# A hybrid attention and pooling layer on eight cores: a new order of loads and tiles in the front, a written-out end, and 70 identity matmuls between the first transposes

## The chip, the cores and the metric

One Trainium2 chip, the same program on its eight cores, each with an eighth of the sequence. The metric is the device time of the slowest core in microseconds (us). On each core five engines work beside each other: PE (TensorE, matmuls and transposes), DVE (VectorE), ACT (ScalarE), POOL (GpSimd) and SP (SyncE, which here only issues transfers). They are tied together by semaphores, written by hand.

## The reference

```python
x <- x + RMSNorm_post( W_out [ attn_out * silu(g_a) ; pool_out * silu(g_p) ] )
[q | k | v | g_a | u_p | g_p] = RMSNorm_pre(x) @ W_in        # 1024 -> 2304
# attention: 8 query heads, 2 key heads of 64; blocks of 128 queries see 384 keys
s = where(|i-j| <= 128 and in range, q.k/8 + rel_bias[bucket(j-i)], -1e30)
p = exp(s - m) / (sum exp(s - m) + exp(sink - m));  o = p @ v
# pooling: four groups of 128 channels, windows 2, 4, 8, 16
y = centred_mean(u, w) - u;  y = (y @ pool_w[g]) * pool_scale
```

x is 16384 x 1024, float32. A core gets 2048 tokens and 128 more on each side.

## The kernel before

The 2304 tokens of a core are 18 x tiles of 128 tokens, the 2048 of its own four segments of 512. The whole program is one list of steps, ORDER, built by `make_order`; each engine walks through the same list and does its part of each step, so the list sets what stands in a row on every engine. The steps by their names:

- `xq`, `xr`, `xs`, `xt` e: sum of squares of x tile e (ACT), its inverse root (POOL), the scaled bf16 tile (DVE for tiles 0 to 9, POOL for 10 to 17; two buffers `xb`), and eight transposes on PE into a bank of PSUM with DVE's copy into `hT`.
- `cast` j: piece j of W_in to bf16 times the norm's gain. Pieces 0 and 1 are k and v, 2 to 5 q, 6 to 9 u, 10 to 13 the attention gate ga, 14 to 17 the pooling gate gp; half of each on ACT, half on POOL. `wout` w: one of eight pieces of W_out (POOL).
- `k`, `v`, `q`, `u`, `ga`, `gp`: the projections, groups of eight matmuls of 128 x 512 over the 1024 inputs (`uh` is the halo of u). ACT empties k, v, q and u; `gate` is silu on ACT and DVE.
- `qk` b,c: the scores of block b for the two heads of pair c (64 pairs in all), DVE adds the bias table `B` and finds the maximum (L858), ACT makes the exponentials (L795) into `P`. `pt` turns P on PE, `dt` by a transposing transfer that SP issues; `pv` is P times V, four or more pairs later; `on` normalises, `ot` turns the result and multiplies it with the gate.
- `wa`, `yt`, `post`, `pp`: the pooling sums (POOL), the difference, the map and the gate.
- `oh` t,half: the output projection of token tile t (eight matmuls), ACT takes the squares, `sr` the inverse root (POOL), `of` scales (DVE), `rs` adds x (POOL) and SP stores.

The order ahead of the first pair is written out by hand. From then on the loop puts one pair and beside it WORK = 1.6 groups from the list `todo`. The end, with the groups left over, came from a short loop. A PE step waits for a free bank of the ring of five.

SP issues the loads. LOADS is the list of those that go through six slots, in order of use, and the load that is six later is issued when a slot's tile has been used. The first EARLY = 6 weight pieces don't use slots: they land in the output buffers and in W_out's place. The two halves of the bias table are read back from a scratch array in DRAM, where ACT writes it after a small matmul (L591); those two reads stood right behind the first six x tiles and six weight pieces. Small masks were loaded from SP at cast 6.

Of the kernel before, what the change touches and what calls it, by code (L numbers as in the profile page):

```python
# [14 lines left out]
D = 1024  # L15
# [15 lines left out]
RING_HT = 12  # L31

# [35 lines left out]
def make_order():  # L68
# [81 lines left out]
    def finish(fresh):  # L150

        put(*[("of", t) for t in fresh])
        put(*[("rs", t) for t in norms])
        norms[:] = fresh

    mark = 0
    for i, pair in enumerate(pairs):
# [7 lines left out]
        soon.clear()  # L165
        for p in pairs:
# [10 lines left out]
        put(*[("xr", e) for e in x_turn])  # L177
# [9 lines left out]
        put(*[("xs", e) for e in x_turn])  # L187
# [32 lines left out]
    last = [[("pv",) + pairs[-2]], [("pt",) + pairs[-1]], [("pv",) + pairs[-1], ("on", 15)], [("ot", 15)]]  # L220
    while todo or sums or norms:
        mark = len(order)
        fresh, sums = sums, []
        if last:
            put(*last.pop(0))
        put(*[("sr", t) for t in fresh])
        if len(todo) > 2 or not last:
            group()
        finish(fresh)
# [77 lines left out]
for tok_ in ORDER:  # L307
    if tok_[0] in ("k", "v", "q", "u", "uh", "ga", "gp", "post", "oh", "xt", "ot", "pt"):
# [18 lines left out]

XS_BY = {e: ("dve" if e < 10 else "pool") for e in range(18)}
# [14 lines left out]
EARLY = 6  # L343
# [49 lines left out]
dve_zero  dve_xb dve_hT dve_gate dve_uh dve_sc dve_pT dve_res dve_rden dve_on dve_cat dve_yT dve_post dve_out dve_rc  # L393
# [4 lines left out]
def build_nc():  # L398
# [68 lines left out]
    identf = tb[:, 0:128]  # L467
    yT = sb("yT", [128, 4, SEG_TOK], BF16)
# [636 lines left out]
```

## Time and profile before

| | |
|---|---|
| median of three runs | 322.93 us (322.51 to 325.11) |
| the profiled execution | 323.96 us |
| spans of its cores | 314.2 to 322.2 us |
| mean granted clock of PE | 0.938 (core 0) to 0.959 |
| busy on core 0: PE, DVE, ACT, POOL | 262.2, 180.3, 176.0, 147.0 us |
| moved by transfers | 52.22 MB, mean 162 GB/s |

Times are counted from the start of core 0's span, the longest. An idle time is the one just before an instruction, with the releaser behind the arrow. The granted clock is 1.00 at full speed and 0.50 at the lower level. The busy share of the whole span (81% for PE) mixes a front in which PE mostly waits with a long middle in which it hardly does, so the stretches have to be looked at one by one.

### The profile page before, as it was taken

The page shows a single profiled execution, that of the slowest core. Times are in us where ns is not written, and L with a number is a line of the kernel's source. Part 1 is how long each engine was busy: PE and PEld are TensorE (multiplying, and loading weights), DVE is VectorE, ACT ScalarE, POOL GpSimd, SP SyncE. Part 2 cuts the span into 40 slices and gives each one's busy share as a digit, 9 for nine tenths or more (in the row PEclk, how much of TensorE's full clock was granted, in tenths as well). Part 3 has the DMA queues.
Part 4 walks back from the last instruction along what each step waited for, and adds up shares of the span by engine and source line. Part 5 has one row for each costly group of instructions (what it writes and reads, how often), then busy time and mean ns, then how long its engine had stood idle before and what let it go on. Part 6 is the DMA issues. An engine that isn't in the chain of part 4 may idle for free.

```text
span 322.2 us, 7359 instructions; the slowest of 8 cores (314.2 to 322.2 us)
## 1 busy us (share of the span) xinstructions
PE 262.2 (81%) x1938; PEld 137.0 (43%) x1970; DVE 180.3 (56%) x450; ACT 176.0 (55%) x453; POOL 147.0 (46%) x202
## 2 busy tenths in 40 slices
PE   0475986169999993998799998989999999977871
PEld 0134343125644441344356755555454444432530
DVE  0250066333547784384775775777665577764654
ACT  3534366236676653376566635957557675643420
POOL 2361133170266748249550374883315673334353
PEclk9998796569999997799999999999999999997998
DMA  5799925952335978217998164499879328553123
GB/s 172 246 330 259 305 71 106 339 180 71 127 133 167 260 212 191 85 29 210 214 241 213 27 165 90 119 253 226 128 193 176 66 39 210 131 106 133 47 83 130
DMA packets 55050, 52.22 MB, mean 162 GB/s; under 512 B 40506, under 2 KB 43068, under 8 KB 55012
## 3 DMA queue, kind: packets, MB, share of 16 engines
q1 hardware_dynamic: 54608, 51.68, 61.6%
q8 instruction: 17, 0.28, 0.4%
q14 instruction: 21, 0.17, 0.2%
q10 hardware_dynamic: 404, 0.09, 0.2%
HBM read 33.92 MB, written 8.40 MB: 131 GB/s over the span
## 4 chain that ended last, share of the span: by engine, by line
PE 59%; issue 10%; POOL 8%; DMA 7%; DVE 6%; ACT 5%; SPq 1%; ACTq 1%; DVEq 0%; POOLq 0%
PE ring L645 26%; PE ring L722 13%; PE sS L669 4%; PE ob L692 4%; DMA sb_slots<-x_ext 3%; PE ring L624 3%; PE ring L633 3%; DMA sb_upT<-onehot 2%; DMA sb_PT<-sb_P 2%; POOL sb_rstd L938 2%; ACT sb_P L795 2%; POOL sb_os L1039 1%; POOL sb_xb L955 1%; PE ring L614 1%; PE ring L679 1%
## 5 line engine op out<-in xcount | busy, mean ns | idle before, releaser
L645 PE MATMUL ring<-sb_hT,sb_Win_b 128*128 128x512 bf16 (+4 forms) x625 | 121.3, 343 | 13.6 <-DVE sb_hT L824 9.1
L795 ACT ACTIVATE sb_P<-sb_sc,sb_nm 128x385 bf16<-128x385 f32 x128 | 77.8, 609 | 53.4 <-DVE sb_nm L858 42.7
L858 DVE CUSTOM_DVE_ANT_0 sb_sc<-sS,sb_B 128x385 f32<-128x385 f32 x128 | 66.3, 555 | 64.9 <-PE sS L669 52.1
L645 PEld LDWEIGHTS ring<-sb_hT,sb_Win_b 128*128 128x128 bf16 x640 | 56.6, 99 | 60.9 <-issue 18.2
L722 PE MATMUL ring<-sb_Wout_b,sb_G 128*128 128x512 bf16 x244 | 61.2, 394 | 12.1 <-POOL sb_Wout_b L950 5.3
L1039 POOL TENSOR_TENSOR sb_os<-sb_os,sb_slots 128x1024 f32<-128x1024 f32 (+1 forms) x16 | 35.5, 2221 | 15.3 <-DVE sb_os L907 15.3
L722 PEld LDWEIGHTS ring<-sb_Wout_b,sb_G 128*128 128x128 bf16 x256 | 24.3, 101 | 38.3 <-issue 15.7
L801 ACT ACTIVATE sb_junk<-ring 128x512 bf16<-128x512 f32 x32 | 18.9, 592 | 28.0 <-PE ring L722 28.0
L1006 POOL TENSOR_TENSOR sb_ta<-sb_upT 128x527 f32<-128x527 f32 x16 | 17.0, 1063 | 31.5 <-DVE sb_upT L839 13.7
L817 DVE TENSOR_SCALAR sb_xb<-sb_slots,sb_rstd 128x1024 bf16<-128x1024 f32 x10 | 9.2, 924 | 35.6 <-POOL sb_rstd L938 34.5
L907 DVE SCALAR_TENSOR_TENSOR sb_os<-ring,sb_rstd,sb_gpost 128x512 f32<-128x512 f32 x32 | 22.5, 745 | 10.0 <-POOL sb_rstd L944 9.9
L936 POOL TENSOR_SCALAR sb_r<-sb_ms 128x1 f32<-128x1 f32 x18 | 4.4, 245 | 49.5 <-ACT sb_junk L742 49.0
L669 PE MATMUL sS<-sb_kT,sb_qT 64*128 64x384 bf16 x128 | 25.2, 337 | 0.4 <-DVE sb_nm L858 0.2
L742 ACT ACTIVATE sb_junk<-sb_slots 128x1024 bf16<-128x1024 f32 x18 | 18.9, 1052 | 10.0 <-DMA sb_slots<-x_ext 9.1
L692 PE MATMUL ob<-sb_v,sb_PT 128*128 128x64 bf16 x384 | 22.0, 195 | 2.6 <-DVE sb_onorm L881 1.2
L795 ACT ACTIVATION_READ_ACCUMULATOR sb_P<-sb_sc,sb_nm 128x1 f32 x128 | 24.0, 187 | 0.0
L942 POOL TENSOR_SCALAR sb_r<-sb_ms 128x1 f32<-128x1 f32 x16 | 4.8, 300 | 41.3 <-ACT sb_junk L801 40.9
L774 ACT ACTIVATE sb_tt<-ring 128x512 f32<-128x512 f32 x32 | 18.5, 588 | 8.3 <-PE ring L645 8.3
L834 DVE SCALAR_TENSOR_TENSOR sb_G<-sb_tt,ring 128x512 bf16<-128x512 f32 x32 | 21.4, 683 | 0.0
L614 PE MATMUL ring<-sb_ident,sb_xb 128*128 128x128 bf16 x144 | 13.4, 248 | 9.2 <-DVE sb_xb L817 6.5
L692 PEld LDWEIGHTS ob<-sb_v,sb_PT 128*128 128x128 bf16 x384 | 14.9, 98 | 13.5 <-issue 13.0
L768 ACT ACTIVATE sb_qT<-ring 128x512 bf16<-128x512 f32 x16 | 9.5, 594 | 16.5 <-PE ring L645 16.4
(80 smaller groups left out, 301.1 us busy)
## 6 DMA issues: line engine op xcount, KB each, us to landing
sb_slots<-x_ext SPq DMA_DIRECT2D x34, 512.0 KB, 4.9
y<-sb_os SPq DMA_DIRECT2D x14, 512.0 KB, 5.0
sb_slots<-w_in SPq DMA_DIRECT2D x12, 512.0 KB, 9.2
sb_slots<-w_out SPq DMA_DIRECT2D x8, 512.0 KB, 3.9
sb_Wout_b<-w_in SPq DMA_DIRECT2D x4, 512.0 KB, 13.8
sb_B<-tab_scr SPq DMA_DIRECT2D x2, 768.0 KB, 14.1
sb_os<-w_in SPq DMA_DIRECT2D x2, 512.0 KB, 12.7
y<-sb_os SPq DMA_DIRECT2D x4, 256.0 KB, 2.1
```

Of the source, the lines that this page charges most:

```text
L645: m = pe.matmul(bank(tok)[:, off:off + m_], lhsT=Win_b[:, dk, wcol:wcol + 128], rhs=hT[:, dk, col:col + m_], start=(dk == 0), stop=(dk == 7))
L669: m = pe.matmul(sS[:, g, 1 - g:385 - g], lhsT=qT[s % 2][64 * g:64 * g + 64, c, (b % 4) * 128:(b % 4 + 1) * 128], rhs=kT[64 * g:64 * g + 64 ...
L692: m = pe.matmul(ob[:, h * 64:(h + 1) * 64], lhsT=PT[:, (n - 1) % NPT, 3 * g + j, :], rhs=v[:, b + j, 64 * g:64 * g + 64], start=(j == 0), ...
L722: m = pe.matmul(bank(tok), lhsT=lhs, rhs=Wout_b[:, ek, half * 512:(half + 1) * 512], start=(ek == 0), stop=(ek == 7))
L742: act.activation(out=junk[:], in_=slot(("xs", e)), func=AF.Square, scale=1.0 / 32.0, accum_out=ms[:, e:e + 1]).then_inc(sig["act_sq"], 1)
L774: act.activation(out=tt[:, (n - 1) % 2, :], in_=bank(tok), func=AF.Tanh, scale=0.5).then_inc(sig["act_tanh"], 1)
L795: act.activation(out=P[:, (n - 1) % 3, 31 + 385 * g:416 + 385 * g], in_=sc[:, g, :], func=AF.Exp, bias=nm[:, g:g + 1], scale=-1.0, accum_o ...
L801: act.activation(out=junk[:, 0:512], in_=bank(tok), func=AF.Square, scale=1.0 / 32.0, accum_out=ms2[:, t, half:half + 1]).then_inc(sig["ac ...
L834: dve.scalar_tensor_tensor(out=G[s % 2][:, c + (4 if which == "gp" else 0), :], in0=tt[:, (n - 1) % 2, :], scalar=1.0, in1=bank(tok[1:]), ...
L858: dve.tensor_tensor_reduce(out=sc[:, g, :], in0=sS[:, g, 0:385], in1=B[:, 4 * g + c, ::-1], scale=-1.0, scalar=3e38, op0=ALU.add, op1=ALU. ...
L907: dve.scalar_tensor_tensor(out=os_[:, t % 2, cols], in0=bank(("oh", t, half)), scalar=rstd2[:, t:t + 1], in1=gpost[:, cols], op0=ALU.mult, ...
L1039: pool.tensor_tensor(out=os_[:, t % 2, 0:n], in0=os_[:, t % 2, 0:n], in1=slot(tok)[:, 0:n], op=ALU.add).then_inc(sig["pool_res"], 1)
```

## The change

In the front, x tiles 6 to 9 with their turns, k1, v1 and the first q group of segment 1 are now ahead of the first pair. The squares of x tiles 1, 3 and 5 go to DVE. u's four weight pieces (6 to 9) land in the gate buffers G, which are free then, so EARLY is 10 and the slots serve x 6 to 9 directly; SP reads the bias table after x tile 3's slot is free, and u's pieces behind it. The masks are issued by ACT. Between the first turns stand 70 matmuls of the identity with itself, into a bank that is not used yet. In the loop, CASTS and RESERVE are changed, the first `oh` waits until all `wout` steps have been placed and then for each W_out piece by itself, and near the end `of` steps go behind the next pair's scores. The end is a list written out by hand, in which the output groups of tile 14 are split in two halves of four matmuls (`oi`, `oh`).

```diff
+    put(("warm", 8, 0), ("xt", 0), ("warm", 8, 1))
     tile(2)
-    put(("xt", 1), ("xq", 3), ("xr", 3))
+    put(("xt", 1), ("warm", 8, 2), ("xq", 3), ("xr", 3))
...
-    put(("q", 0, 0), ("q", 0, 1))
+    put(("q", 0, 0))
     tile(5)
-    put(("q", 0, 2), ("bias",), ("q", 0, 3), ("xt", 5))
+    put(("xq", 6), ("xr", 6), ("q", 0, 1), ("xt", 5), ("xs", 6), ("xq", 7), ("xr", 7), ("q", 0, 2), ("xt", 6), ("xs", 7))
+    put(("xq", 8), ("xr", 8), ("q", 0, 3), ("xt", 7), ("k", 1), ("xs", 8), ("xq", 9), ("xr", 9), ("bias",), ("v", 1), ("xt", 8), ("xs", 9))
+    put(("q", 1, 0), ("xt", 9))
...
-CASTS = (0, 1, 1, 2, 1)
-RESERVE = 3
+CASTS = (1, 1, 2, 2, 1)
+RESERVE = 2
+LATE_OF = 56
+XQ_DVE = (1, 3, 5)
...
+                if tok == ("xs", B_AT):
+                    sp.wait_ge(sig["scr"], 16)
+                    sp.dma_start(out=B[:, 0:4, 0:384], ...
+                if tok == ("xs", U_AT):
+                    for i in range(6, EARLY):
+                        load_w_in(i, early[i], f"lw{i}")
...
+            elif kind == "warm":
+                for _ in range(tok[1]):
+                    pe.matmul(ob[:, 0:128], lhsT=ident[:], rhs=ident[:], start=True, stop=True)
```

PE in the front, from its first matmul. L591 and L609 are the bias table's, L614 and L632 the turns of x tiles (eight matmuls each), L667 the identity matmuls, L624 and L642 k, L633 and L651 v, L645 and L663 q. Before:

```order
L591 MATMUL ring<-sb_upT,sb_relb 8x512
L614 MATMUL ring<-sb_ident,sb_xb 128x128 x32
L624 MATMUL ring<-sb_hT,sb_Win_b 128x512 x8
L633 MATMUL ring<-sb_Win_b,sb_hT 128x128 x32
L614 MATMUL ring<-sb_ident,sb_xb 128x128 x8
L645 MATMUL ring<-sb_hT,sb_Win_b 128x512 x32
L614 MATMUL ring<-sb_ident,sb_xb 128x128 x8
L669 MATMUL sS<-sb_kT,sb_qT 128x384
```

and now, from the last turn before k0:

```order
L632 MATMUL ring<-sb_ident,sb_xb 128x128 x8
L667 MATMUL ob<-sb_ident 128x128 x20
L642 MATMUL ring<-sb_hT,sb_Win_b 128x512 x8
L651 MATMUL ring<-sb_Win_b,sb_hT 128x128 x32
L632 MATMUL ring<-sb_ident,sb_xb 128x128 x8
L667 MATMUL ob<-sb_ident 128x128 x16
L663 MATMUL ring<-sb_hT,sb_Win_b 128x512 x16
L632 MATMUL ring<-sb_ident,sb_xb 128x128 x8
L663 MATMUL ring<-sb_hT,sb_Win_b 128x512 x8
L632 MATMUL ring<-sb_ident,sb_xb 128x128 x8
L663 MATMUL ring<-sb_hT,sb_Win_b 128x512 x8
L632 MATMUL ring<-sb_ident,sb_xb 128x128 x8
```

The identity matmuls stand between the turns, and the q groups alternate with turns of x tiles 5 to 9 where they had stood in one piece.

SP's loads, from the four early q pieces on. Before:

```order
L520 DMA sb_Wout_b<-w_in 128x2x512 x4
L529 DMA sb_slots<-x_ext 128x1024
L558 DMA sb_B<-tab_scr 128x4x384
L559 DMA sb_B<-tab_scr 128x4x384
L520 DMA sb_slots<-w_in 128x2x512
L529 DMA sb_slots<-x_ext 128x1024
L520 DMA sb_slots<-w_in 128x2x512
L529 DMA sb_slots<-x_ext 128x1024
```

and now:

```order
L538 DMA sb_Wout_b<-w_in 128x2x512 x4
L547 DMA sb_slots<-x_ext 128x1024 x5
L592 DMA sb_B<-tab_scr 128x4x384
L593 DMA sb_B<-tab_scr 128x4x384
L538 DMA sb_G<-w_in 128x2x512 x4
L597 DMA sb_ta<-pool_w 128x4x128
L538 DMA sb_slots<-w_in 128x2x512 x8
L552 DMA sb_slots<-w_out 128x1024 x6
```

x tiles 6 to 9 have moved ahead of the bias table and are no longer mixed with weight pieces.

PE late in the kernel, pairs (14,0) to (15,0). L669 and L690 are scores, L692 and L713 P times V, L700 and L721 the turn of a block's result, L722 and L746 output groups, L672 and L693 the mask of the last block. Before:

```order
L669 MATMUL sS<-sb_kT,sb_qT 128x384 x2
L692 MATMUL ob<-sb_v,sb_PT 128x64 x6
L722 MATMUL ring<-sb_Wout_b,sb_G 128x512 x8
L710 MATMUL ring<-sb_yT,sb_poolw_b 128x512
L669 MATMUL sS<-sb_kT,sb_qT 128x384 x2
L692 MATMUL ob<-sb_v,sb_PT 128x64 x6
L722 MATMUL ring<-sb_Wout_b,sb_G 128x512 x8
L710 MATMUL ring<-sb_yT,sb_poolw_b 128x512
L722 MATMUL ring<-sb_Wout_b,sb_G 128x512 x8
L669 MATMUL sS<-sb_kT,sb_qT 128x384
```

and now:

```order
L690 MATMUL sS<-sb_kT,sb_qT 128x384 x2
L713 MATMUL ob<-sb_v,sb_PT 128x64 x6
L721 MATMUL ring<-sb_ident,sb_onorm 128x128 x4
L690 MATMUL sS<-sb_kT,sb_qT 128x384 x2
L713 MATMUL ob<-sb_v,sb_PT 128x64 x6
L746 MATMUL ring<-sb_Wout_b,sb_G 128x512 x16
L690 MATMUL sS<-sb_kT,sb_qT 128x384 x2
L713 MATMUL ob<-sb_v,sb_PT 128x64 x6
L690 MATMUL sS<-sb_kT,sb_qT 128x384 x2
L713 MATMUL ob<-sb_v,sb_PT 128x64 x6
L690 MATMUL sS<-sb_kT,sb_qT 128x384
```

Output groups have moved away from between these pairs; three of the four have none.

## Rows read from the trace of the kernel before

**Rows 1.** Span and mean granted clock of the slowest core.
```profile
core 0: 322.2 us, clock 0.938
```

**Rows 2.** Core 0 by stretch: length, busy time by engine, clock, DMA share, GB/s.
```profile
0.00:11.00 11.00, 1.68 (x2) 0.12 (x2) 0.85 (x3) 2.64 (x4) 2.22 (x13) 1.00 0.58 167
11.00:20.60 9.60, 4.18 (x33) 3.09 (x32) 4.83 (x7) 6.67 (x13) 6.00 (x12) 1.00 0.98 313
20.60:27.50 6.90, 6.84 (x48) 4.54 (x48) 1.05 (x1) 0.86 (x2) 2.93 (x5) 1.00 0.99 311
27.50:36.80 9.30, 5.74 (x16) 2.14 (x16) 0.69 (x1) 3.36 (x6) 0.00 (x0) 0.63 1.00 271
42.00:67.30 25.30, 11.94 (x97) 7.58 (x99) 13.43 (x32) 14.07 (x35) 8.80 (x16) 0.66 0.61 181
67.30:123.50 56.20, 54.42 (x416) 27.26 (x422) 32.47 (x90) 34.10 (x82) 27.08 (x42) 0.97 0.60 169
123.50:128.85 5.35, 0.04 (x2) 0.03 (x1) 2.67 (x6) 1.55 (x5) 4.66 (x6) 0.68 0.66 157
128.85:200.00 71.15, 67.63 (x539) 37.16 (x548) 44.88 (x112) 42.28 (x115) 33.39 (x39) 0.98 0.62 144
200.00:215.00 15.00, 12.68 (x124) 8.20 (x126) 10.51 (x28) 11.45 (x30) 13.01 (x16) 1.00 0.64 174
215.00:280.00 65.00, 64.18 (x456) 31.57 (x464) 44.18 (x121) 41.57 (x115) 30.05 (x35) 1.00 0.69 140
280.00:315.10 35.10, 28.31 (x189) 13.26 (x190) 20.98 (x49) 13.92 (x43) 14.89 (x15) 0.95 0.33 106
```
The five busy times are those of PE, PEld, DVE, ACT and POOL, in this order.

**Rows 3.** PE's instructions in order of time: start, us, operation, idle before.
```profile
67.28 3.19 PE L645 MATMUL ring<-sb_hT,sb_Win_b 128*128 128x512 bf16 x7 [9.05 <-DVE sb_hT L824]
...
128.85 3.55 PE L722 MATMUL ring<-sb_Wout_b,sb_G 128*128 128x512 bf16 x8 [5.31 <-POOL sb_Wout_b L950]
...
291.98 3.78 PE L722 MATMUL ring<-sb_Wout_b,sb_G 128*128 128x512 bf16 x10 [1.73 <-DVE sb_G L896]
```

**Rows 4.** The chain that ended last: start, us, what.
```profile
52.30 10.14 DMA sb_slots<-x_ext
...
71.52 1.73 PE ring L645 x8
...
79.76 0.27 PE sS L669 x2
...
80.31 0.34 PE ring L679 x6
```

**Rows 5.** The front in order of time, PE and ACT.
```profile
20.66 3.57 PE L624 MATMUL ring<-sb_hT,sb_Win_b 128*128 128x512 bf16 x8 [1.05 <-DVE sb_hT L824]
...
24.03 3.10 PE L633 MATMUL ring<-sb_Win_b,sb_hT 128*128 128x128 bf16 x32
...
27.70 2.56 ACT L754 ACTIVATE sb_Win_b<-sb_Wout_b,sb_gpre 128x512 bf16<-128x512 f32 x4
...
31.14 9.60 PE L645 MATMUL ring<-sb_hT,sb_Win_b 128*128 128x512 bf16 x31 [3.56 <-ACT sb_Win_b L754]
...
42.00 0.32 PE L669 MATMUL sS<-sb_kT,sb_qT 64*128 64x384 bf16 x1
```

**Rows 6.** Transfers: issues, KB each, median us from issue to landing.
```profile
sb_B<-tab_scr SPq DMA_DIRECT2D x2, 768.0 KB, 14.1
...
sb_PT<-sb_P SPq DMA_TRANSPOSE x48, 4.2
```

**Rows 7.** Costliest groups: busy us, mean ns, idle before.
```profile
L795 ACT ACTIVATE sb_P<-sb_sc,sb_nm 128x385 bf16<-128x385 f32 x128 | 77.8, 609 | 53.4 <-DVE sb_nm L858 42.7
L858 DVE CUSTOM_DVE_ANT_0 sb_sc<-sS,sb_B 128x385 f32<-128x385 f32 x128 | 66.3, 555 | 64.9 <-PE sS L669 52.1
...
L795 ACT ACTIVATION_READ_ACCUMULATOR sb_P<-sb_sc,sb_nm 128x1 f32 x128 | 24.0, 187 | 0.0
```

**Rows 8.** PE at the last pair's scores.
```profile
300.40 0.33 PE L669 MATMUL sS<-sb_kT,sb_qT 64*128 64x384 bf16 x1
```

More of the change, by code:

```diff
@@ L111, in ready @@
         if kind == "oh":
-            return placed.get(("ot", s), mark) < mark and placed.get(("pp", s // 4, 3), mark) < mark and (i >= len(pairs) or len(todo) > RESERVE + 2)
+            return not wouts and placed.get(("ot", s), mark) < mark and placed.get(("pp", s // 4, 3), mark) < mark and (i >= len(pairs) or len(todo) > RESERVE + 2)
         blk = BLOCK_OF[kind]
@@ L150, in finish @@
     def finish(fresh):
-        put(*[("of", t) for t in fresh])
         put(*[("rs", t) for t in norms])
         norms[:] = fresh
+        if i < LATE_OF:
+            put(*[("of", t) for t in fresh])
+        else:
+            late.extend(("of", t) for t in fresh)
     mark = 0
@@ L165, in make_order @@
         soon.clear()
+        if i < 63:
+            put(*late)
+            late.clear()
         for p in pairs:
@@ L176, in make_order @@
         x_scale = []
-        put(*[("xr", e) for e in x_turn])
+        put(*[("xr", e) for e in x_turn if ("xr", e) not in placed])
         put(*[("sr", t) for t in fresh])
@@ L186, in make_order @@
         cast(CASTS[min(i, len(CASTS) - 1)])
-        put(*[("xs", e) for e in x_turn])
+        put(*[("xs", e) for e in x_turn if ("xs", e) not in placed])
         n = 2 if len(adds) > 6 else 1
@@ L218, in make_order @@
     assert not (adds or posts or pps or gates or soon), (todo, adds, posts, pps, gates, soon)
[L220 to L229, printed above, removed]
+    assert todo == [("oh", t, h) for t in (14, 15) for h in range(2)], todo
+    put(*late)
+    put(*[("sr", t) for t in sums])
+    put(("oi", 14, 0), ("oh", 14, 0), ("pv", 15, 2))
+    put(*[("of", t) for t in sums])
+    put(("pt", 15, 3), ("oi", 14, 1), ("pv", 15, 3), ("on", 15), ("oh", 14, 1))
+    put(*[("rs", t) for t in norms + sums])
+    put(("ot", 15), ("sr", 14), ("oh", 15, 0), ("of", 14), ("oh", 15, 1), ("rs", 14), ("sr", 15), ("of", 15), ("rs", 15))
     return order
@@ L325 @@
 SHARED_RS = (14, 15)
+XQ_BY = {e: ("dve" if e in XQ_DVE else "act") for e in range(18)}
+XQ = {e: (f"{XQ_BY[e]}_sq", sum(XQ_BY[i] == XQ_BY[e] for i in range(e + 1))) for e in range(18)}
 XS_BY = {e: ("dve" if e < 10 else "pool") for e in range(18)}
@@ L484, in build_nc @@
     early += [Wout_b[:].rearrange("p a b -> p (a b)").bitcast(F32)[:, i * 1024:(i + 1) * 1024] for i in range(4)]
+    early += [G[i // 2][:].rearrange("p a b -> p (a b)").bitcast(F32)[:, i % 2 * 1024:i % 2 * 1024 + 1024] for i in range(4)]
     def slot(tok):
@@ L718, in pe_program @@
                     pe.wait_ge(sig["dve_post"], 4 * (s + 1))
-                wait_bank(tok)
-                for ek in range(8):
+                if not second:
+                    wait_bank(tok)
+                for ek in range(4 if second else 0, 4 if kind == "oi" else 8):
+                    if t == 0 and half == 0:
+                        pe.wait_ge(sig["pool_wout"], ek + 1)
                     lhs = G[s % 2][:, ek, qb * 128:(qb + 1) * 128]
                     m = pe.matmul(bank(tok), lhsT=lhs, rhs=Wout_b[:, ek, half * 512:(half + 1) * 512], start=(ek == 0), stop=(ek == 7))
-                m.then_inc(sig["pe_group"], 1)
+                if kind == "oh":
+                    m.then_inc(sig["pe_group"], 1)
     def act_program():
```

61 lines of the change are left out of this document (35 added, 26 removed).

## The prediction

> **What bounds the kernel now.** I read the cores and spans first, then the busy time by stretch, then what PE waited for, and last the chain that ended last in the front. The profiled execution took 323.96 us; its slowest core spans 322.2 us [rows 1], so 1.8 us lie around the span, and it was 1.0 us above the median of 322.93. I make the sum on core 0's span, add 1.8 and take off 1.0.
>
> By stretch [rows 2] PE is the bound from 67.3 us to 280: it is busy 54.42 of 56.20 and 64.18 of 65.00 us in the two cleanest stretches. It is not the bound in the front: between 42.0 and 67.3 it works 11.94 of 25.3 us. The largest single wait is 9.05 us ahead of the first group of q of segment 1 [rows 3]; the chain goes back from there to the landing of an x tile, 10.14 us after its issue at 52.30 [rows 4]. The bus was not full before that: 181 GB/s over that stretch against 311 in 20.6 to 27.5 [rows 2]. The x tile's load was issued late because it stands on SP behind slots that are freed only as weight casts go by. So the front loses time through the order of its loads, and the work after it is a queue of PE work: what the front gains comes off the end nearly one for one, as long as PE finds its next work ready. Further losses are one wait of 5.31 us for the last tiles of Wout [rows 3], and the end, where PE works 28.31 of 35.1 us, with a tail of 7.1 us (315.1 to 322.2) after its last matmul.
>
> **The first pair of the new order.** I walk to its first score matmul (42.00 us before, [rows 5]).
>
> The key group k0 started at 20.66 [rows 5]. It needs four turned x tiles. The squares of x1 and x3 are now made on DVE. No row shows this operation; from below it costs what the move frees on ScalarE (a gain, nothing), from above a fused DVE operation of 385 elements takes 555 ns [rows 7], which scaled to 1024 is 1.48 us each. DVE does them between the scaling and the copies of the same tiles, in the chain, so I take the upper end for one of the two and get k0 at 22.3 (range 20.7 to 23.5). Three small loads go to ScalarE's queue ahead of its first square; I cost them at nothing, because the turn of x0 waits for the bias-table matmul anyway. If that cover is gone, they are inside the 23.5. The 54 identity matmuls ahead of k0 take about 0.11 us each, 6 us; PE is busy only 4.18 of 9.6 us between 11.0 and 20.6 [rows 2], so they fit into 5.4 idle us but for a few tenths.
>
> What they buy: k0 and v0 ran 3.57 and 3.10 us [rows 5], where eight matmuls at full speed take 1.73 [rows 4]. The granted clock is recorded as 1.00 there, but by their duration they ran at the lower level (1.2 GHz). With the identity matmuls PE works almost without a pause from 11 us on, longer than the 6 us of work after which the matmuls of q sped up (of the 31, 15 at 0.427 and 16 at 0.2 make the 9.60 us of [rows 5]). I take full speed: k0 1.75, v0 1.8, end at 25.8 instead of 27.1. Then the old chain returns: ScalarE empties v0's bank and does four casts (2.56 us, [rows 5]), and q starts 4.0 us after v0's end, as before: 29.8 against 31.14. So the identity matmuls and the DVE squares do not bring q forward by more than 1.3 us. But q runs fast: before, 15 of its matmuls ran at half speed (31 took 9.60 us, [rows 5]), because the clock had fallen in the 3.56 us pause; now the pause after the 16 identity matmuls is about 2.3 us.
>
> From q's start PE has in a row five q groups (5 x 1.73), five turns of x tiles (about 0.5 each), k1 and v1 (1.0 each), 13.2 us, plus 0.3 us for waits: the first pair starts at **43.3 us**. The x chain keeps up, since ScalarE has 0.6 + 1.25 us per tile against 2.2 us of PE. The bias table must have landed. By bytes: 4.84 MB moved by 20.6 us and 6.99 by 27.5 [rows 2]; ahead of the table stand now 16 loads of 0.524 MB (8.39 MB), with it 9.96; at 271 GB/s that is 38.5 us. The same sum for before (12 loads and the table, 7.86 MB) gives 30.7, and the trace has 17.4 + 14.1 = 31.5 [rows 6]. So the table comes some 5 us before it is needed, and the eight loads of x 6 to 9 and of u behind and ahead of it are what moves off the later wait. The last u weights land by 46, and the first u group comes about 11 us after the first pair.
>
> **The queue of work after it.** From 67.3 to 315.1 PE was busy 227.3 us (sum of the stretches, [rows 2]). Of it 5.2 us is matmuls at half speed: 1.7 in the group at 67.28, 1.7 in that at 128.85, 1.5 in the ten at 291.98 and its neighbours [rows 3]; so 222.0 at full speed. The new order does, after its first pair begins, the same less q(1,0) and one turn (2.2), and more by four edge pairs, one plain pair, four turns of P and one P times V. An edge pair I take at 0.85 (two matmuls of 0.32 [rows 5] and two short ones), a plain one takes 0.27, a turn of P 0.34 [rows 4]; with the one P times V 5.4 together. That makes 222.0 - 2.2 + 5.4 = **225.2 us**, and without any wait PE would be done at 268.5.
>
> **The waits that are left.** (a) The first pairs follow each other with heavy ScalarE work: 1.5. (b) Between 67.3 and 280 PE idled 13.8 us: 1.8, 5.3, 3.5, 2.3 and 0.8 by stretch, with a rounding [rows 2]. The 5.3 is the first output group, which was placed ahead of the last two casts of Wout; it is now placed behind them and waits tile by tile. I let it go, with its slow matmuls, and keep the rest, 8.4, because it comes from GpSimd's mixed queue, which holds the same work. (c) The end before the last pair: before 4.0 idle and 1.5 slow. Now four groups fewer stand between the last pairs, since the front has taken them: pairs (14,0), (14,2), (14,3), (15,0), (15,2) have none. A pair alone cannot go faster than DVE's and ScalarE's turn over its two halves, about 1.6 us (two halves of 609 + 187 ns on ScalarE, [rows 7]), while PE has 0.5 to 1.0 of work: five times about 0.9, which makes 4.5, and half-speed matmuls of the two groups between them, 2.5 more. And SP's transposes of P now stand behind four output stores that wait for GpSimd: with 4.2 us to land [rows 6] the second of block 14 comes some 2 us late. Sum 9. From above it is 15, if every one of the four is late; from below 4, if none is. (d) After the last pair starts, PE needed 14.7 us (300.40 [rows 8] to 315.1), of which 2.7 idle. One group fewer stands there and one is split, so the chain of the last block (turn, copy, P times V, normalise, turn) is covered less: 3 idle. Sum of (a) to (d): **21.9**.
>
> 268.5 + 21.9 = 290.4, and the tail of 7.1 stays as it is, in the same steps: 297.5 us of span, 299.3 as an execution, **298.3 us** against the median: 24.6 us less, 7.6%. The largest term is the match of work: the new order reaches at 46.5 us what the old one had reached at 67.3.
>
> **Rivals.**
> 1. *Fewer waits.* The order is new throughout, and the middle's 8.4 us and the end's 9 could halve; PE's own 225 us then set all. For it: PE finds work at once in [rows 2], 215 to 280. Against: GpSimd's queue is the same. 298.3 - 9 = 289.
> 2. *The identity matmuls don't do what they are for.* If the clock stays at its lower level into k0 and falls again before q, 2.9 + 3.2 us come back: 304. For it: core 0 lost it in a pause of 3.56 us. Against: the pause is shorter now.
> 3. *The wait moves.* Wout's 7.0 us with its slow matmuls comes back in another form (gates, GpSimd's scaling of x 10 to 13 which now meets the casts of Wout), or the transposes behind the stores cost 5 more: 305 to 310, say 307.
> 4. *The front is later.* If x 9 or the table lands late (the loads run only at the 181 GB/s of 42.0 to 67.3, [rows 2]), the first pair waits: (9.96 - 6.99)/0.181 gives 43.9, 0.6 later than it is needed, and from there on each us costs one. With k0 at its upper bound and a table at 48 it is 303.
> 5. *Slower than before: the clock of dense work.* All eight cores will now be dense from 30 us on. If the granted clock of that work fell, its 225 us would grow by the inverse; at a mean of 0.90 the whole gain is gone, at 0.88 the time is 329. Against it: [rows 2] shows 1.00 in 215 to 280 at 98.7% busy, and eight cores ran like that. The rule behind it is in the Trainium skill, "TensorE: Matmul & The Clock Gate", Part 1: once three cores of a die run dense matmuls a current limit takes the die to 13/16 of the clock. By that rule the sum would be some 52 us longer, about 350. The trace speaks against it: the dense stretch has 1.00.
>
> **How the numbers follow.** Forecast 0.50 (own range 293 to 303), fewer waits 0.17, identity matmuls without effect 0.10, the wait moves 0.14, later front 0.04, slower clock 0.03, and 0.02 that the gains cancel within 1% (which is about what a measurement of this kernel can tell from no change). The range is 289 to 308: below lies part of rival 1, above part of rivals 3 and 5. Faster by over 1%: 0.95, within 0.02, slower 0.03.
>
> **What would show it.** Right: the first score matmul at 41 to 46 us; the wait of 9 us for an x tile gone; k0's eight matmuls in under 2 us; q's start near 30, set by ScalarE's casts; no wait for Wout over 1 us; PE over 95% busy from 45 to about 260; bare pairs 1.7 us apart in the last 30 us. Wrong: a wait for the table or for u's weights, the granted clock below 1 in the middle, or PE idle more than 12 us between the first pair and the last ten pairs.

## The result, and the profile after

The changed kernel took **313.9 us** (median; the kernel before on the same chip 325.1), ratio 0.9666 with a 95% interval of 0.9637 to 0.9695 over five rounds; a first comparison on another chip gave 314.1 us and 0.9679 (0.960 to 0.976). Faster, by 3.3% where 7.6% was forecast: 15.6 us above 298.3, and outside the range of 289 to 308. All gains below are differences of such ratios from 0.9666, times 324 us. Each ratio has an interval of about 0.004 to either side, so a difference of two is known to about 0.005, or 1.6 us.

The profiled execution took 313.2 us. The slowest core, as in [rows 1], was core 5:

```profile
core 5: 312.1 us, clock 0.949
```

By stretch, to be held against [rows 2]; the columns are stretch, length, PE's busy time, granted clock, DMA share, GB/s:

```profile
46.50:80.00 33.50, 32.33 (x265) 1.00 0.57 181
80.00:120.00 40.00, 36.30 (x235) 0.96 0.68 162
120.00:140.00 20.00, 17.75 (x124) 0.91 0.94 216
140.00:180.00 40.00, 39.91 (x377) 1.00 0.81 148
180.00:200.00 20.00, 18.88 (x180) 1.00 1.00 225
200.00:240.00 40.00, 38.09 (x274) 1.00 0.74 130
240.00:260.00 20.00, 19.16 (x119) 1.00 0.59 140
260.00:270.00 10.00, 7.00 (x50) 1.00 0.42 78
270.00:280.00 10.00, 6.55 (x50) 0.85 0.73 166
280.00:290.00 10.00, 10.00 (x51) 0.64 0.25 72
```

From 46.5 to 260 PE idles 11.1 of 213.5 us, and the clock falls twice. From 260 to its last matmul at 304.95 it idles 9.4 us, and from 279 to 298 much of its work runs at the lower level.

The front on core 5, PE in order of time (for [rows 5]):

```profile
19.90 0.61 PE L632 MATMUL ring<-sb_ident,sb_xb 128*128 128x128 bf16 x8 [2.69 <-DVE sb_xb L852]
20.35 1.76 PE L667 MATMUL ob<-sb_ident 128*128 128x128 bf16 x20
21.90 3.12 PE L642 MATMUL ring<-sb_hT,sb_Win_b 128*128 128x512 bf16 x8
24.86 1.95 PE L651 MATMUL ring<-sb_Win_b,sb_hT 128*128 128x128 bf16 x32
...
30.50 5.30 PE L663 MATMUL ring<-sb_hT,sb_Win_b 128*128 128x512 bf16 x16 [2.35 <-ACT sb_Win_b L782]
...
44.25 1.89 PE L663 MATMUL ring<-sb_hT,sb_Win_b 128*128 128x512 bf16 x8 [1.05 <-DVE sb_hT L859]
...
46.52 0.33 PE L690 MATMUL sS<-sb_kT,sb_qT 64*128 64x384 bf16 x1
```

PE paused 2.69 us ahead of this turn, the fourth. The turn still ran at full speed, 0.61 us for its eight matmuls; the clock fell within the 20 identity matmuls behind it, and the key group k0 ran eight matmuls in 3.12 us, against 1.89 at full speed. At 30.50, behind 2.35 us of waiting for q's weights, 16 matmuls take 5.30 us instead of 3.61. The first score matmul, 42.00 in the old order, stands at 46.52, but with ten x tiles turned and nine groups done; on the eight cores it lies between 44.3 and 46.5.

Core 5 is the slowest, and the others don't all do as it does. The same rows on core 1:

```profile
20.19 1.01 PE L632 MATMUL ring<-sb_ident,sb_xb 128*128 128x128 bf16 x8 [2.69 <-DVE sb_xb L852]
...
23.06 1.89 PE L642 MATMUL ring<-sb_hT,sb_Win_b 128*128 128x512 bf16 x8
...
30.33 3.61 PE L663 MATMUL ring<-sb_hT,sb_Win_b 128*128 128x512 bf16 x16 [2.26 <-ACT sb_Win_b L782]
```

Here the turn behind the pause was slow, and k0 and q ran at full speed. The pause of 2.69 us is on all eight cores, and k0 is at full speed on five of them (0 to 3 and 6); the pause ahead of q is 2.26 to 2.64 us, and q is at full speed on three (1, 3 and 6). So how long PE waits doesn't by itself say what its clock does next.

The waits of 9.05 and 5.31 us of [rows 3] are gone. PE's larger waits in the middle and at the end now:

```profile
84.92 2.73 PE L663 MATMUL ring<-sb_hT,sb_Win_b 128*128 128x512 bf16 x8 [2.40 <-ACT sb_Win_b L782]
...
130.54 3.39 PE L746 MATMUL ring<-sb_Wout_b,sb_G 128*128 128x512 bf16 x8 [2.25 <-DVE sb_os L942]
...
264.74 1.89 PE L746 MATMUL ring<-sb_Wout_b,sb_G 128*128 128x512 bf16 x8 [1.99 <-DVE sb_os L942]
...
274.07 0.32 PE L690 MATMUL sS<-sb_kT,sb_qT 64*128 64x384 bf16 x1 [0.58 <-DVE sb_nm L893]
...
275.71 0.32 PE L690 MATMUL sS<-sb_kT,sb_qT 64*128 64x384 bf16 x1 [0.55 <-DVE sb_nm L893]
...
278.77 1.01 PE L713 MATMUL ob<-sb_v,sb_PT 128*128 128x64 bf16 x12 [1.99 <-DVE sb_onorm L916]
...
282.37 6.01 PE L746 MATMUL ring<-sb_Wout_b,sb_G 128*128 128x512 bf16 x16
```

Read each row's duration with its wait: a full-speed group of eight takes 1.89 us, so the wait at 130.54 cost 2.25 us and then 1.5 us more. The waits for casts (0.88 to 1.09 and 2.40 us) and this one (2.25 to 2.27) are on all eight cores; the slow matmuls behind it are on four of them (1, 3, 5 and 6). Why GpSimd was late there is seen in its own rows:

```profile
126.80 0.97 POOL L973 TENSOR_TENSOR sb_rstd<-sb_r,sb_nhalf 128x1 f32<-128x1 f32 x1
127.86 0.30 POOL L977 TENSOR_SCALAR sb_r<-sb_ms 128x1 f32<-128x1 f32 x1
128.31 0.56 POOL L979 TENSOR_TENSOR sb_rstd<-sb_r,sb_nhalf 128x1 f32<-128x1 f32 x1
```

The statistic of the output tile (L977, L979), on which the bank that PE needs depends, stands behind the one of an x tile (L973) that nobody needs yet.

### The profile page after: what moved, and what is told of

It reads as the page before. It is cut to its first block, busy times and chain, and to the rows that moved or that the text cites. A ratio compares the mean times of both kernels' runs of the same rounds, so it can differ in the third digit from the quotient of the medians.

```text
span 312.1 us, 7531 instructions; the slowest of 8 cores (307.0 to 312.1 us)
## 1 busy us (share of the span) xinstructions
PE 268.0 (86%) x2040; PEld 140.9 (45%) x2040; DVE 183.9 (59%) x456; ACT 173.7 (56%) x447; POOL 146.7 (47%) x202
## 4 chain that ended last, share of the span: by engine, by line
PE 73%; DVE 7%; issue 6%; DMA 5%; POOL 4%; ACT 3%; ACTq 1%; DVEq 0%; POOLq 0%; SPq 0%
PE ring L663 32%; PE ring L746 17%; PE sS L690 5%; PE ob L713 5%; PE ring L642 3%; PE ring L651 3%; DMA sb_PT<-sb_P 2%; DMA sb_upT<-onehot 2%; PE ring L700 2%; PE ring L632 2%; DVE sb_os L942 2%; PE ring L721 1%; DVE sb_onorm L916 1%; ACT sb_Win_b L782 1%; POOL sb_rstd L973 1%
## 5 line engine op out<-in xcount | busy, mean ns | idle before, releaser
L663 PE MATMUL ring<-sb_hT,sb_Win_b 128*128 128x512 bf16 (+4 forms) x640 | 123.0, 341 | 7.5 <-ACT sb_Win_b L782 5.6
L663 PEld LDWEIGHTS ring<-sb_hT,sb_Win_b 128*128 128x128 bf16 x640 | 56.3, 99 | 56.1 <-issue 12.2
L746 PE MATMUL ring<-sb_Wout_b,sb_G 128*128 128x512 bf16 x256 | 65.6, 404 | 7.2 <-DVE sb_os L942 4.5
L1074 POOL TENSOR_TENSOR sb_os<-sb_os,sb_slots 128x1024 f32<-128x1024 f32 (+1 forms) x16 | 35.5, 2220 | 19.0 <-DVE sb_os L942 19.0
L746 PEld LDWEIGHTS ring<-sb_Wout_b,sb_G 128*128 128x128 bf16 x256 | 24.7, 103 | 35.8 <-issue 14.7
L977 POOL TENSOR_SCALAR sb_r<-sb_ms 128x1 f32<-128x1 f32 x16 | 4.8, 299 | 49.6 <-ACT sb_junk L829 49.1
L713 PE MATMUL ob<-sb_v,sb_PT 128*128 128x64 bf16 x384 | 22.9, 198 | 5.6 <-DVE sb_onorm L916 3.6
L690 PE MATMUL sS<-sb_kT,sb_qT 64*128 64x384 bf16 x128 | 25.4, 338 | 1.9 <-DVE sb_nm L893 1.8
L713 PEld LDWEIGHTS ob<-sb_v,sb_PT 128*128 128x128 bf16 x384 | 15.6, 100 | 17.3 <-issue 17.1
L859 DVE COPY sb_hT<-ring 128x1024 bf16<-128x1024 bf16 x18 | 12.4, 688 | 14.5 <-PE ring L632 14.5
L852 DVE TENSOR_SCALAR sb_xb<-sb_slots,sb_rstd 128x1024 bf16<-128x1024 f32 x10 | 8.0, 800 | 16.4 <-POOL sb_rstd L973 16.4
L690 PEld LDWEIGHTS sS<-sb_kT,sb_qT 64*128 64x128 bf16 x128 | 7.1, 93 | 22.9 <-issue 20.5
L770 ACT ACTIVATE sb_junk<-sb_slots 128x1024 bf16<-128x1024 f32 x15 | 15.8, 1053 | 2.2 <-DMA sb_slots<-x_ext 1.1
```

What stands on the lines that cost most here:

```text
L663: m = pe.matmul(bank(tok)[:, off:off + m_], lhsT=Win_b[:, dk, wcol:wcol + 128], rhs=hT[:, dk, col:col + m_], start=(dk == 0), stop=(dk == 7))
L690: m = pe.matmul(sS[:, g, 1 - g:385 - g], lhsT=qT[s % 2][64 * g:64 * g + 64, c, (b % 4) * 128:(b % 4 + 1) * 128], rhs=kT[64 * g:64 * g + 64 ...
L713: m = pe.matmul(ob[:, h * 64:(h + 1) * 64], lhsT=PT[:, (n - 1) % NPT, 3 * g + j, :], rhs=v[:, b + j, 64 * g:64 * g + 64], start=(j == 0), ...
L746: m = pe.matmul(bank(tok), lhsT=lhs, rhs=Wout_b[:, ek, half * 512:(half + 1) * 512], start=(ek == 0), stop=(ek == 7))
L1074: pool.tensor_tensor(out=os_[:, t % 2, 0:n], in0=os_[:, t % 2, 0:n], in1=slot(tok)[:, 0:n], op=ALU.add).then_inc(sig["pool_res"], 1)
```

## The experiments

Sixteen runs; the first ones undo or strengthen one part, the later ones put the gains together. `after_again` is the changed kernel itself and gave the ratio 0.9666 above.

> The changed kernel as it is, on the same chip and in the same call as the next three, so that these can be compared with it through the shared runs of the kernel before. Expected: a ratio of 0.965 to 0.97 to the kernel before, and the same waits at the same places (0.9 and 2.4 us for weight casts near 71 and 85 us, 2.25 us for a bank at 130 us, some 9 us idle from 260 us on).

The same waits came at the same places, on all eight cores. But the first score matmul lies between 43.6 and 48.4 us (median 46.3, against 45.0 in the first profile), and k0 and q are at full speed on two cores only (0 and 2). So the front of one and the same kernel differs by a us or more from one profile to the next.

**Front: what carries it.** Without the identity matmuls (`no_identity`):

```diff
-                for _ in range(tok[1]):
+                for _ in range(0):
```

> The changed kernel without its 70 identity matmuls (an edit of one number; the order is the same). Theory A, they only bring the clock up for the last turns of x tiles and lose it again before k0: without them k0 and v0 run at half speed throughout (3.5 and 3.1 us against 3.1 and 1.95), q(0,0) starts about 1 us later than 30.5, the first score matmul at 47 to 48.5 instead of 46.5, and the whole is 0.5 to 2 us slower than the changed kernel (ratio to the kernel before about 0.972). Theory B, they hold the clock through k0 and v0 and shorten the pause before q enough that q keeps its speed on most cores: without them the first score matmul is 3 to 5 us later. Theory C, they cost what they take, 6 to 9 us of PE time that stands in the way of the turns: without them the first pair is 1 us or more earlier.

Measured 313.9 us, ratio 0.9633 (0.958 to 0.969): no difference that can be told from nothing. k0 took 3.57 us on seven cores and 3.16 on the slowest, so the identity matmuls do shorten k0, by up to 1.7 us, on the cores where the clock is up by then. But q is at full speed on six of the eight cores without them, and only on three (two in `after_again`) with them. The first score matmul lies at 46.1 us by the median of the cores, between the two profiles of the changed kernel. That what k0 gains is lost again at q is read from these counts, not tried. Theory A is right on k0 and, by the median, on q's start (31.4 us), and wrong on the whole, which is not slower; theories B and C have the first pair wrong.

More of them (`more_identity`):

```diff
-("xt", 2), ("warm", 10, 3)
+("xt", 2), ("warm", 44, 3)
-("xt", 4), ("warm", 16, 5)
+("xt", 4), ("warm", 54, 5)
```

> The changed kernel with 44 identity matmuls instead of 10 ahead of the fourth turn of an x tile and 54 instead of 16 ahead of q. Theory A, the clock falls in the pause of 2.7 us ahead of that turn and in the 2.35 us ahead of q, and more of them bridge both: k0 takes 1.9 us instead of 3.1, q's first 16 matmuls 3.5 instead of 5.3, the first score matmul comes 2 to 3 us earlier, and the whole is 1.5 to 3 us faster. Theory B, the clock falls whatever small matmuls run (the columns are too few or too short): k0 and q keep their half speed, and the identity matmuls, each twice as long then, delay k0 or q by 0 to 2 us: the same or slower.

Measured 311.4 us, ratio 0.9586 (0.956 to 0.961), 2.6 us faster. Core 5:

```profile
16.25 2.62 PE L667 MATMUL ob<-sb_ident 128*128 128x128 bf16 x44
19.66 0.61 PE L632 MATMUL ring<-sb_ident,sb_xb 128*128 128x128 bf16 x8 [0.79 <-DVE sb_xb L852]
...
21.32 1.89 PE L642 MATMUL ring<-sb_hT,sb_Win_b 128*128 128x512 bf16 x8
23.04 1.95 PE L651 MATMUL ring<-sb_Win_b,sb_hT 128*128 128x128 bf16 x32
...
25.27 3.18 PE L667 MATMUL ob<-sb_ident 128*128 128x128 bf16 x54
28.59 3.61 PE L663 MATMUL ring<-sb_hT,sb_Win_b 128*128 128x512 bf16 x16
```

k0 and q run at full speed on all eight cores, and the first score matmul comes at 43.3 to 44.6 us. Theory A: they hold the clock where they fill the pause, and the changed kernel had too few of them in the two places that count.

The place of u's first weights (`u_late`, EARLY = 6 for 10), and that of the bias table (`table_first`, B_AT = 0 for 3):

> The changed kernel with one number changed, the count of w_in jobs that have a place of their own, 6 instead of 10: u's first weights are loaded through the six slots again, in turn behind the x tiles, no longer into the gate buffers at 21 us. Theory A, this place is what freed the front: the loads of x 6 to 9 keep their turn, but u's weights then come late, PE waits for their casts at the first u groups (near 62 us) or for the k and q groups behind the same slots, 3 to 9 us in all, and the kernel is slower than the changed one by about that (ratio 0.975 to 0.995). Theory B, the order of the x tiles alone made the gain, and u's weights would have landed in time either way: within 1 us of the changed kernel.

> The changed kernel with one number changed, so that SP issues the two loads of the bias table behind x 6 instead of behind x 9 (1.57 MB ahead of x 7 to 9, and SP waits for the table's scratch at some 12 us before it issues them). Theory A, what freed the front is that x 6 to 9 are loaded ahead of the w_in tiles of the later casts, and the table's place is worth little, since it lands at about 41 us for a need at 46: the first score matmul moves by less than 1 us and the kernel stays within 1.5 us of the changed one (ratio 0.962 to 0.971). Theory B, the table ahead of x 7 to 9 takes 1.57 MB / 0.27 = 5.8 us of the bus from them: PE waits for turned x tiles between 35 and 45 us, and the kernel is 2 to 6 us slower.

`u_late`: 313.9 us, ratio 0.9668 (0.962 to 0.971), the same (theory B). SP issued u's weights from 33.6 us on through the slots (core 5), and they were in time. `table_first`: 318.9 us, ratio 0.985 (0.980 to 0.991), 6.1 us slower (theory B). The first score matmul came at 52.0 to 53.6 us on four cores and at 44.0 to 46.6 on the other four; on core 2:

```profile
45.18 1.01 PE L632 MATMUL ring<-sb_ident,sb_xb 128*128 128x128 bf16 x8 [4.33 <-ACT sb_qT L796]
```

ScalarE's q copy, named there, had been done for long; x 7, issued at 24.1 behind the table, set its time. So the table behind x 9 is worth 6 us of the front's gain, and u's place nothing. That the rest comes from the x tiles' own turn ahead of the casts was not tried by itself, nor were the squares on DVE, the masks on ScalarE's queue and the later first output group.

**Middle: separate waits.** The output's statistics ahead of those of x (`sr_first`), and the casts up to two pairs earlier (`casts_early`):

```diff
-        put(*[("xr", e) for e in x_turn if ("xr", e) not in placed])
         put(*[("sr", t) for t in fresh])
+        put(*[("xr", e) for e in x_turn if ("xr", e) not in placed])
```

```diff
-CASTS = (1, 1, 2, 2, 1)
+CASTS = (1, 1, 2, 2, 2, 2, 1)
```

> The changed kernel with two lines of the pair loop exchanged: GpSimd's rsqrt step for a finished output tile is placed ahead of that of the x tiles of the same pair. One place should change: the output statistics near 128 us no longer stand on GpSimd behind an x tile's scaling, on which PE waited 2.25 us for a free bank at 130.5 us and then ran the group there 1.5 us slower. Theory A, PE's idle time in the middle is a sum of such separate waits, each worth its size: this kernel is 2.5 to 4 us faster than the changed one. Theory B, the middle's pace is set by other engines, and a wait taken away comes back a few pairs later: no more than 1 us faster, with the idle time at another place.

> The changed kernel with the casts of w_in placed up to two pairs earlier (two to a pair in four pairs instead of two), so that the last one is placed one pair ahead of the first group that reads it, not in the same pair. Theory A, the middle's idle time is a sum of separate waits that come from the order: PE's waits for casts (0.9 us near 71, 2.4 near 85 with 1.0 us of half-speed matmuls behind it) go, and the kernel is 2.5 to 4.5 us faster than the changed one (ratio to before lower by 0.008 to 0.014). Theory B, ScalarE and GpSimd are the bound of the first pairs: earlier casts only push the exponentials back, the wait appears on PT or the scores some pairs earlier, and the gain is under 1 us.

`sr_first`: 311.4 us, ratio 0.959 (0.955 to 0.963), 2.5 us faster. `casts_early`: 311.5 us, ratio 0.9592 (0.956 to 0.962), 2.4 us faster. The row of `sr_first` at the same place (core 6) shows half of the wait and none of the slow matmuls, and so do the other seven cores:

```profile
129.18 1.89 PE L746 MATMUL ring<-sb_Wout_b,sb_G 128*128 128x512 bf16 x8 [1.15 <-DVE sb_os L942]
```

In `casts_early` both waits for casts are gone, and a wait of 1.10 us for an x tile and one of 1.72 for an output buffer have come. Theory A for both, at the lower end or just under it.

**End.** The old end's loop (`old_end`; it puts back the lines that the change takes out at the end, and RESERVE = 3), 1.5 groups to a pair throughout (`spread`), and 1.2 from pair 48 on (`even_end`):

```diff
-WORK = 1.6
+WORK = 1.5
```

```diff
-        work += WORK
+        work += WORK if i < 48 else 1.2
```

> The changed kernel with the end loop of the kernel before (the output's statistics placed at once again, the planned loop in place of the written-out one, no split group, a reserve of 3 groups); front and middle are those of the changed kernel up to pair 56. Theory A, the written-out end is worth little, because both ends leave the pairs of blocks 14 and 15 bare: within 1.5 us of the changed kernel. Theory B, the written-out end earns what the old one lost after the last pair: the old end is 2 to 5 us slower than the changed kernel. Theory C, holding back the statistics is itself what makes the end wait (1.99 us for the normalised block at 278.8 us): the old end is 1.5 us or more faster.

> The changed kernel with one number changed, 1.5 groups of matmuls to a pair instead of 1.6: four more groups are left for the last eight pairs, so that these have 2, 2, 1, 2, 2, 0 groups between them where the changed kernel had pairs without any. Theory A, the end loses its time because the pairs of blocks 14 and 15 stand bare (9.4 us idle and 5.7 us at half speed from 260 us on): the idle time and the half-speed matmuls there fall by 4 to 8 us, the waits for casts near 71 and 85 us ease as well since the groups come later, and the kernel is 3 to 8 us faster than the changed one (ratio to before 0.945 to 0.96). Theory B, the end is bound by its chain of stores, normalising and P times V whatever stands between the pairs: no change beyond 1.5 us. Theory C, groups that come later only move what they wait for, as the gates and post steps of the last segment now meet the end: slower by 1 us or more.

> The changed kernel with 1.2 groups to a pair from pair 48 on instead of 1.6: the middle is untouched, the groups of the last 15 pairs are the same but stand one to a pair, and only two pairs without a group are left (five before). Theory A, bare pairs and the falling clock cost the end 6 to 8 of its 15 us: idle and half-speed time from 240 us on fall by 3 to 6 us, and so does the whole (ratio lower by 0.01 to 0.019). Theory B, the loss follows the number of pairs that stand with less than 1.6 groups, because a pair then takes its own pace of DVE, ScalarE and SP's transposes: the losses are spread over 15 pairs instead of 8, 0.3 to 0.6 us each, and the whole stays within 1.5 us or is slower, as with 1.5 groups over the whole kernel.

`old_end`: 317.5 us, ratio 0.9766 (0.973 to 0.980), 3.2 us slower; the written-out end is worth that (theory B). `spread`: 320.5 us, ratio 0.9875 (0.983 to 0.992), 6.8 us slower (theory C). Its end was better filled, but the middle lost more, here 4.40 us at a place where the changed kernel lost 2.25:

```profile
128.23 3.57 PE L746 MATMUL ring<-sb_Wout_b,sb_G 128*128 128x512 bf16 x8 [4.40 <-DVE sb_os L942]
```

`even_end`, where the middle's order is untouched: 307.0 us, ratio 0.9454 (0.943 to 0.948), **6.9 us faster**, the largest single gain and a little more than theory A asked. From 240 us to its last matmul core 5 does 344 matmuls in 58.95 us where the changed kernel took 64.95 for as many: PE is 3.3 us less busy, as fewer run at half speed, and 2.7 less idle. Its end:

```profile
255.00:270.00 15.00, 14.03 (x95) 1.00 0.62 138
270.00:280.00 10.00, 9.87 (x68) 1.00 0.49 145
280.00:290.00 10.00, 6.93 (x51) 0.78 0.14 54
```

**Together.** The four edits that gained (`all_four`), the same with 34, 20 and 14 identity matmuls ahead of the last three waits (`all_four_fill`), and only front and end (`even_more`):

> The four edits that each helped alone, together: the statistics ahead of the x tiles, the casts up to two pairs earlier, 1.2 groups to a pair from pair 48 on, and the longer runs of identity matmuls. Theory A, the losses were separate waits and separate falls of the clock, one after the other on PE: they add up (2.4 + 2.4 + 6.9 + 2.5 = 14.2 us), less what overlaps where the casts shift the middle by a pair: 299 to 303 us, ratio to before 0.92 to 0.933. That would be the time that was forecast for the changed kernel, 298.3. Theory B, a part of them is one and the same slack (an earlier front brings more waits behind it, as the changed kernel showed): 304 us or more, ratio over 0.936.

> As all_four, and 34, 20 and 14 identity matmuls on TensorE ahead of the three waits that follow the last pair's scores (1.8, 1.1 and 0.9 us in the kernel with 1.2 groups at the end), written into the bank that the next step takes. Theory A, the clock falls in the first of these pauses and the matmuls behind it run at half speed (3.57 us for 8 in place of 1.89, and 1.73 and 1.03 for two halves): with the pause filled they keep their speed, 1.5 to 3 us come off, ratio lower than all_four by 0.005 to 0.009. Theory B, what PE wins there it waits for the last block's chain (copy, P times V, normalise, turn): within 0.7 us of all_four, with larger waits in place of slow matmuls.

> Only two of the four edits together: 1.2 groups to a pair from pair 48 on, and the longer runs of identity matmuls. The middle's order is that of the changed kernel, word for word. Theory A, single gains add up as long as the order of the middle is not moved: 6.9 + 2.5 us below the changed kernel, 304.5 us, ratio 0.936 to 0.940, as fast as all four together, and what the other two edits gain is what they lose by moving the middle by a pair. Theory B, the earlier front is itself what the middle gives back in waits for turned P: ratio 0.942 or more.

`all_four`: 304.4 us, ratio 0.9388 (0.934 to 0.943), 9.0 us faster than the changed kernel, where the single gains add up to 14.4: theory B. `all_four_fill`: 304.7 us, ratio 0.9396 (0.936 to 0.943), no gain. From the last score matmul to the last of all it takes 13.83 us on each core, and `all_four` takes 12.8 to 15.6 (median 14.2). So the fillers kept the clock up, as theory A has it, but the stretch is 1.0 us longer than on the cores where it stayed up without them: theory B on the whole. `even_more`: 306.6 us, ratio 0.9423 (0.938 to 0.946), 7.9 us where the sum is 9.5; its interval leaves both theories open. What had come in `all_four`, on core 5:

```profile
170.35 0.33 PE L713 MATMUL ob<-sb_v,sb_PT 128*128 128x64 bf16 x6 [2.12 <-DMA sb_PT<-sb_P]
```

On the eight cores such waits for a turned P, three to five on each, make 4.9 to 7.9 us. SP shows why (start of the issue, us):

```profile
161.71 0.33 SPq L547 DMA_DIRECT2D sb_slots<-x_ext  x1
162.14 0.38 SPq L565 DMA_DIRECT2D y<-sb_os  x1
162.67 12.03 SPq L581 DMA_TRANSPOSE sb_PT<-sb_P  x5
```

GpSimd's residual (L1074) ended at 161.6; load and store wait for it, and the transposes stand behind them. The P of the first of these was complete at 157.3 us; it was issued at 162.67 and landed at 170.2, 7.5 us later, where the median is 4.2. So it was late by the queue and also slow beside the load and the store; the next edit moves both, and what each costs was not separated. `stores_later` is `all_four` with the load and the store behind the next transpose:

```diff
+        sp_order, held = [], []
+        for tok in ORDER:
+            if tok[0] == "rs" and tok[1] < 11:
+                held.append(tok)
+                continue
+            sp_order.append(tok)
+            if tok[0] == "dt":
+                sp_order += held
+                held = []
-        for tok in ORDER:
+        for tok in sp_order:
```

> As all_four, with one edit on SP's queue: for output tiles 0 to 10 the store and the load that stands beside it, which both wait for GpSimd's residual, are issued behind the next transpose of P instead of ahead of it. Theory A, what all_four gave back (11.5 us over the single gains' sum left 4.6 unaccounted) are PE's waits for turned P, 4 to 7 us on each core (1.2 at 139, 1.2 to 2.3 at 166, 2.2 to 2.8 at 243, 0.9 to 1.6 at 271), because the transposes queue behind a store that waits for GpSimd: most of them go, and the kernel is 3 to 5 us faster than all_four (ratio 0.923 to 0.930). Theory B, the transposes themselves are the limit at one pair in 2.6 us (they land some 4.7 us after their issue, and the bus is busy with loads): the waits stay within a third of their size, and the whole is within 1.5 us of all_four. Theory C, later stores free the output buffers later and PE waits for banks of the output groups instead: slower than all_four.

In that text the numbers ahead of "4 to 7 us" are garbled: the single gains add up to 14, together they gave 9, and 5 were open. Measured **295.7 us**, ratio 0.909 (0.906 to 0.912): 9.7 us faster than `all_four`, more than theory A asked. The waits for a turned P are 0.3 and 0.5 us on two cores and none on the rest, and the cores lie between 290.5 and 294.4 us (295.4 to 302.7 in `all_four`). The same edit alone, on the changed kernel (`after_stores`) and on the kernel before (`before_stores`, tiles 0 to 9):

> The changed kernel with the one edit on SP's queue alone (stores and loads beside the output tiles 0 to 10 behind the next transpose of P). Theory A, the edit earns what PE waited for turned P: the changed kernel shows 1.7 us of that on its slowest core and none to 1 us on most others, so it gains 0.5 to 1.7 us (ratio 0.961 to 0.966), and the 9 us that it gave on top of the four edits is a wait that these had brought up from under others. Theory B, the edit earns more than the trace calls a wait for turned P, because each core's worst case sets the time of the whole: 4 us or more (ratio 0.955 or less).

> The kernel before with the same edit on SP's queue (for output tiles 0 to 9). Theory A, its trace shows no wait of PE for a turned P by transfer at all (the waits over 0.4 us from 70 us on are for the output's buffers, GpSimd's tiles and normalised blocks), so nothing is gained: within 1.5 us of the kernel before, ratio 0.996 to 1.004. Theory B, the earlier transposes shorten other waits that hang on them: 2 us or more faster. Theory C, the later loads of x for the residual keep GpSimd and the output's buffers waiting, 1.7 us and 1.7 us in the trace before: slower by 1.5 us or more.

`after_stores`: 312.2 us, ratio 0.9629 (0.959 to 0.967), 1.2 us, not told from nothing. `before_stores`: 324.0 us, ratio 0.9976 (0.9945 to 1.0006), nothing. Theory A twice: SP's queue cost almost nothing until the other waits were gone, and then 9.7 us. How those divide between the 5 to 8 us of waits and the slow matmuls behind them (5.32 us for 32 in place of 3.66 after the wait at 170.35) was read, not tried.

## Why the prediction missed

*The first pair.* Forecast 43.3 us, measured 44.3 to 46.5. Right: the key group's start (22.3; 21.90), that ScalarE's casts set q's start (29.8; 30.50), no wait for u's weights. The table landed before it was needed, but in two halves at 39.7 and 42.8 us where 38.5 was forecast; the slack covered that. **Wrong: "I take full speed"** for k0 ("k0 1.75") and "q runs fast"; v0 did run at full speed, in 1.95 us. I had counted 54 identity matmuls against the idle time in all and not looked at where they stand. Only 10 stood in the longest pause, which stayed at 2.69 us, and 2.35 us stayed ahead of q. On core 5 that cost 1.2 us at k0 and 1.7 at q. The copy of the last x tile (1.05 us) was left out; cores 1, 3 and 6, where both ran at full speed, begin at 44.3 to 44.8. With the two pauses filled, `more_identity` lies at 43.3 to 44.6. This is rival 2, at half its price, and on the slowest core; on others it cost nothing. The forecast had read core 0 alone: in that same trace q's first 16 matmuls took 3.61 us on cores 4 to 7, behind pauses of 3.15 to 3.39 us, so there too a pause alone did not decide.

*The work after it.* Forecast 225.2 us; after the first pair PE was busy 238.0 us on core 5, of which some 8.2 are matmuls at half speed, so 229.8. About 2 of the 4.6 us are in the rows of before: core 0's trace holds 625 of 640 and 244 of 256 matmuls of the two largest kinds, and a part of each missing one was read as idle time instead of work. From the first q group of segment 1 on, PE is busy 227.3 and 226.3 us on the two cores that lack such records (0 and 6), and 228.4 to 229.7 on the six whose records are complete. So the term was too small, and the 8.4 us of kept waits too large by most of these 2 us. The other 2.6 us were not traced to a row.

*The waits in the middle.* Forecast 9.9 us with the first pairs, some 8 without the missing records; measured 11.1 idle and 2.5 slow, 13.6. **This is the step that failed most: "I let it go, with its slow matmuls, and keep the rest, 8.4".** Wout's wait did go, 7.0 us with its slow matmuls. But the casts that PE now meets earlier (0.88 and 2.40 us, and 0.8 slow) and an output statistic behind an x tile (2.25, and 1.5 slow), 7.9 us together, came in its place. That is rival 3; what the middle took above its forecast is less than these, 3.7 us, or nearly 6 with the missing records set right, as other waits had gone. `sr_first` and `casts_early` show it place by place, 2.5 and 2.4 us.

*The end.* The bare pairs stand 1.64 us apart (274.07, 275.71), as said, and the tail is 7.15 us. But 12 us were forecast and 15.1 measured (9.4 idle, 5.7 at half speed). The two waits of 1.99 us, for an output buffer and for a normalised block, were not in it, and the clock fell behind the second. What I had listed as transposes behind stores did not wait there at all. `even_end` shows that 6.9 us, most of them of these 15, were a matter of where the groups stand.

*The sum.* 3.2 (front), 8.3 (middle, 4.6 of it in the work), 3.1 (end): the 14.6 us by which the span was missed. The rivals were priced one at a time, and the range ended just above the 307 of rival 3. Half of rival 2 and a good part of rival 3 came together, with a dearer end and more work than was counted. Rival 5, on the other hand, did not come: the granted clock is 1.00 from 140 to 260 us on all eight cores, whose PEs are 96 to 97% busy, and the falls that were looked at came behind a pause of PE. The rule of the Trainium skill ("TensorE: Matmul & The Clock Gate", Part 1) of 13/16 for dense work on three cores or more of a die is not what these eight cores showed.

## What to carry to other kernels

When an order is written anew, the waits of the old one say little about those of the new: for each group that moves up, look at who fills its operands and frees its bank, and whether that step was placed ahead of it by a pair, not in the same one. Thin stretches at the end are worth filling from the dense ones just before them, and filler matmuls count only in the pause that would drop the clock: 70 of them between the turns earned nothing that could be measured here, and 72 more in two pauses 2.6 us. When a clock or a wait is read from one core, look at the other seven before it goes into a sum. A queue that waits for a slow engine ahead of a transfer that others need (a store ahead of a transpose) can cost nothing today and 3% once the rest is tight, so try such an edit again after each gain.

## What the hardware showed

- On core 5 TensorE's clock fell around pauses of 2.69 and 2.35 us in the front and of 1.99 us at 278.8, and matmuls behind ran at half speed (8 in 3.12, 16 in 5.30, 16 in 6.01 us). But the same pause goes both ways from core to core: behind 2.26 to 2.64 us ahead of q it was up on three cores and down on five, behind 2.25 to 2.27 us near 130 us up on four and down on four, and behind 1.99 us near 262 us fully up on five. Behind 1.15 us near 129 us (`sr_first`), and for k0 behind the 0.79 to 0.80 us ahead of the fourth turn (`more_identity`), it was up on all eight.
- DVE's fused square of 128x1024 f32 took 1.22 and 0.08 us; 1.48 was estimated from the 385-element row of [rows 7].
- The three more small loads on ScalarE's queue moved its table load from 4.55 to 6.35 us and its first square from 6.50 to 7.94, beside the bias-table matmul, as assumed.
